# Mixer A's third output projection spread over two heads, with its multiplies, its last transposes and its set-up moved in the order of issue

## What was changed

- The third output projection (job of head 6) is planned with half of its work in head 6 and half in head 7, where it stands beside the fourth. At the end of head 6 only the projection of head 7 is drained. Before a group of head 7 is transposed into the buffer that the third output projection still reads, that projection is carried past the tiles of this group.
- The multiply by the bias stands in the iteration of its own pair, after half of the filler's share (with the other half behind it), and no longer at the end of the iteration before.
- The last group's transposes of head 7 are issued in the MLP's first quarter, after four of its steps, ahead of the rest of the fourth output projection.
- In layer 0's first projection, normalization runs up to three tiles ahead of the group that is projected, and the lambda arithmetic on VectorE and ScalarE is issued there; its two small matrix products and what follows them stay behind the bias table.

```diff
--- before.py
+++ after.py
@@ -421,8 +421,10 @@
     k.op(DVE, lambda: nc.vector.tensor_copy(gsubT[:], PS[1][:, 72:74]), [PB[1]], [lamB])
 
 
+    lrowB = Buf("lrow")
+
     def late_init():
-        lB = Buf("lrow")
+        lB = lrowB
         k.op(DVE, lambda: nc.vector.memset(one1, 1.0), [], [lB])
         lv = lrow.rearrange("p (l q t d) -> p l q t d", l=2, q=2, t=2)
         pv = lpr.rearrange("p (a d) -> p a d", a=4)
@@ -437,6 +439,9 @@
             k.op(DVE, lambda: nc.vector.tensor_scalar(lsc[:, 8 + lj:9 + lj], lsc[:, 8 + lj:9 + lj], l0, 1.0 / SQEPS, ALU.subtract, ALU.mult),
                  [lB], [lB])
             k.op(DVE, lambda: nc.vector.tensor_scalar(gsubT[:, lj:lj + 1], gsubT[:, lj:lj + 1], 1.0 - l0, None, ALU.mult), [misc, lamB], [lamB])
+
+    def late_init2():
+        lB = lrowB
         k.op(PE, lambda: nc.tensor.matmul(PS[0][:, 0:2], one1, lsc[:, 8:10], start=True, stop=True), [lB], [PB[0]])
         k.op(PE, lambda: nc.tensor.matmul(PS[1][:, 0:48], one1, prow, start=True, stop=True), [lB, misc], [PB[1]])
         k.op(DVE, lambda: nc.vector.tensor_copy(lamb[:, :, 2:3], PS[0][:, 0:2].unsqueeze(2)), [PB[0], lamB], [lamB])
@@ -842,9 +847,9 @@
             return ARENA[:, o:o + 8 * w].rearrange("p (c f) -> p c f", c=8)[:, :, (t - t0) * 128:(t - t0) * 128 + R]
         return f
 
-    def make_need(gl, stream):
+    def make_need(gl, stream, ahead=0):
         def need(g):
-            for t in (range(4 * g, 4 * g + 4) if g < 4 else [16]):
+            for t in (range(4 * g, min(4 * g + 4 + ahead, NT)) if g < 4 else [16]):
                 while t not in ndone.get(gl, ()):
                     next(stream)
         return need
@@ -855,12 +860,20 @@
         arena_barrier(BKN + [BCK, ONESB], OTK + [junk2B])
         k.op(DVE, lambda: nc.vector.memset(Vall_ap(0, 0, NVT)[:, :, 128:129], 1.0), [], VB[0])
         k.mark(f"A{li} proj0")
-        drain(proj_A(j, 0, make_need(li, stream)))
+        need = make_need(li, stream, 3 if li == 0 else 0)
+        if li == 0:
+            base = need
+
+            def need(g):
+                base(g)
+                if g == 4:
+                    late_init()
+        drain(proj_A(j, 0, need))
         drain(stream)
         arena_barrier(HNall, otA_all)
         if li == 0:
             build_E()
-            late_init()
+            late_init2()
             arena_barrier(fa_init, TB + OPB)
             arena_barrier([flipB, ERB], QTB[1:2] + KTB[1] + VB[1])
         k.op(DVE, lambda: nc.vector.memset(Vall_ap(1, 0, NVT)[:, :, 128:129], 1.0), [], VB[1])
@@ -917,10 +930,19 @@
                     return
                 credit[0] -= c
 
-        def drain_bg():
-            while bgq:
-                step_bg()
+        passed = set()
+
+        def drain_bg(only=None):
+            for e in [e for e in bgq if only is None or e[3] == only]:
+                drain(e[0])
+                bgq.remove(e)
+            mid[0] = False
             credit[0] = 0.0
+
+        def pass_group(gi):
+            for e in [e for e in bgq if e[3] == 6]:
+                while not all(t in passed for t in groups_A[gi]["tiles"]):
+                    next(e[0])
 
         def emit_qk(n):
             h, gi, _, _, subs = steps[n]
@@ -1031,6 +1053,8 @@
                      [OPB[r], fb["d"]], [OTK[r]])
 
             def s5():
+                if h == 7:
+                    pass_group(gi)
                 bank = bg_bank()
                 pbf = PS[bank].bitcast(BF16)
                 for qi in range(G):
@@ -1041,11 +1065,11 @@
                      [PB[bank], lamB], [OTA[h % 3][gi]])
                 done[(h, gi)] = True
             n = it[0]
-            pending.append((n + 1, sw, r))
+            pending.append((n + 1, sw, r, False))
             for qi in range(G):
-                pending.append((n + 1, lambda qi=qi: sq(qi), r))
+                pending.append((n + 1, lambda qi=qi: sq(qi), r, False))
             for d, f in ((2, s3), (2, s3b), (3, s4), (4, s5)):
-                pending.append((n + d, f, r))
+                pending.append((n + d, f, r, d == 4 and h == 7 and gi == len(groups_A) - 1))
 
         def run_pending(n):
             for x in sorted([x for x in pending if x[0] <= n], key=lambda x: x[0]):
@@ -1054,9 +1078,9 @@
 
         def add_jobs(h):
             if h + 1 < 8:
-                bgq.append([proj_A(j, h + 1), PROJ_A_NS, 0.0])
+                bgq.append([proj_A(j, h + 1), PROJ_A_NS, 0.0, "proj"])
             if h % 2 == 0 and h >= 2:
-                bgq.append([oproj_A(j, h // 2 - 1, lambda t: (h - 1, grp_of_tile[t]) in done, None), OPROJ_NS, 0.0])
+                bgq.append([oproj_A(j, h // 2 - 1, lambda t: (h - 1, grp_of_tile[t]) in done, passed.add if h == 6 else None), OPROJ_NS, 0.0, h])
             if h == 7:
                 ns = norm_stream(4 + li, list(range(8)), mhT3(0), lambda t: mhTB, 8192, 4, None, lambda: hTB + HNall, [mhTB])
 
@@ -1064,14 +1088,14 @@
                     emit_sq(t)
                     if t < 10:
                         next(ns, None)
-                bgq.append([oproj_A(j, 3, lambda t: (7, grp_of_tile[t]) in done, after), OPROJ_NS, 0.0])
+                bgq.append([oproj_A(j, 3, lambda t: (7, grp_of_tile[t]) in done, after), OPROJ_NS, 0.0, h])
 
         def last_of_head(p):
             return p == P - 1 or phead[p + 1] != phead[p]
 
         def fill_plan(h):
             ps = [p for p in range(P) if phead[p] + (1 if last_of_head(p) else 0) == h]
-            tot = 1.04 * ((PROJ_A_NS if h + 1 < 8 else 0) + (OPROJ_NS if (h % 2 == 0 and h >= 2) or h == 7 else 0))
+            tot = 1.04 * ((PROJ_A_NS if h + 1 < 8 else 0) + OPROJ_NS * {2: 1.0, 4: 1.0, 6: 0.5, 7: 1.5}.get(h, 0.0))
             w = {p: sum(act_ns[n] for n in pairs[min(p + 1, P - 1)]) for p in ps}
             lo = {p: 1800.0 if (p > 0 and pend_[p - 1]) or last_of_head(p) else 0.0 for p in ps}
             a0, a1 = 0.0, 10.0
@@ -1089,8 +1113,6 @@
         for n in pairs[0]:
             emit_qk(n)
             emit_exp(n)
-        for n in pairs[0]:
-            emit_mul(n)
         for p in range(P):
             it[0] = p
             if p == 0 or phead[p - 1] != phead[p]:
@@ -1099,7 +1121,7 @@
                 add_jobs(0)
             if p + 1 < P:
                 if last_of_head(p):
-                    drain_bg()
+                    drain_bg("proj" if phead[p] == 6 else None)
                 for n in pairs[p + 1]:
                     emit_qk(n)
                     emit_exp(n)
@@ -1107,19 +1129,31 @@
                     add_jobs(phead[p] + 1)
             run_pending(p)
             split = len(pairs[p]) == 2 and not (p > 0 and pend_[p - 1])
-            run_bg(plan[p] * (0.5 if split else 1.0))
-            for i, n in enumerate(pairs[p]):
-                if i == 1 and split:
-                    run_bg(plan[p] * 0.5)
-                emit_pv(n)
-            if p + 1 < P:
-                for n in pairs[p + 1]:
+            for i, ns in enumerate([[n] for n in pairs[p]] if split else [pairs[p]]):
+                share = plan[p] * (0.25 if split else 0.5)
+                run_bg(share)
+                for n in ns:
                     emit_mul(n)
+                run_bg(share)
+                for n in ns:
+                    emit_pv(n)
+        drain_bg(6)
+        late = [x for x in pending if x[3]]
+        for x in late:
+            pending.remove(x)
         run_pending(10 ** 9)
         k.mark(f"A{li} tail")
         while not all(t in ndone.get(4 + li, ()) for t in range(8)):
             next(bgq[0][0])
-        return bgq.pop(0)[0] if bgq else iter(())
+        rest_ = bgq.pop(0)[0] if bgq else iter(())
+
+        def carry():
+            for _ in range(4):
+                yield 1
+            for x in late:
+                x[1]()
+            yield from rest_
+        return carry()
 
     def layer_B(li, j, stream):
         arena_barrier(A_bufs + M_bufs, [b for b in B_bufs if b not in hTB and b not in WQB])
```

## What the kernel has to compute

```python
def diff_attn_core(q, k, v, bias, mask, lam):
    s = jnp.einsum('bqhmd,bkhmd->bhmqk', q, k, preferred_element_type=jnp.float32) * (A_DK ** -0.5)
    s = s + jnp.transpose(bias, (2, 3, 0, 1))[None]
    if mask is not None:
        s = jnp.where(mask, s, NEG)
    p = jax.nn.softmax(s, axis=-1)
    a = p[:, :, 0] - lam * p[:, :, 1]  # (B,H,Q,K)
    return jnp.einsum('bhqk,bkhe->bqhe', a.astype(v.dtype), v)

def diff_out(o, subln_g, w_o, lam_init):
    B, S = o.shape[:2]
    o = rms_norm(o, subln_g) * (1.0 - lam_init)
    return o.reshape(B, S, A_V) @ w_o

def sq_relu_mlp(h, w_up, w_down):
    return jnp.square(jax.nn.relu(h @ w_up)) @ w_down
```

## The kernel as it stood

| what | value |
|---|---|
| times of two executions | 3715.75 and 4022.0 us |
| the profiled execution | 3714.73 us |
| its span, slowest core (fastest core) | 3713.5 us (3700.9 us) |
| busy, of the span: TensorE, VectorE, ScalarE, GpSimd | 90%, 52%, 39%, 20% |
| mean granted clock of the slowest core | 0.976 |
| chain that ended last: TensorE, VectorE, issue, ScalarE | 79%, 9%, 6%, 3% |
| TensorE waiting in the first 150 us, line 636 behind line 513 | 23.3 us in 5 waits |
| TensorE waiting in the first 150 us, line 440 behind line 439 | 5.6 us, once |

### Profiler output for the unedited kernel

How to read it: one execution, slowest core, us unless ns; L and a number is a source line. 1 busy time by engine, 2 the same in 40 slices (tenths; PEclk the granted TensorE clock), 3 DMA queues, 4 the chain that set the end, 5 groups by cost and what they waited for, 6 DMA issues and landing times.

```text
span 3713.5 us, 71672 instructions; the slowest of 8 cores (3700.9 to 3713.5 us)
## 1 busy us (share of the span) xinstructions
PE 3356.1 (90%) x24660; PEld 1837.2 (49%) x25016; DVE 1944.4 (52%) x3628; ACT 1462.2 (39%) x3134; POOL 726.6 (20%) x897
## 2 busy tenths in 40 slices
PE   5888887899999989999989888879999989899997
PEld 3556554444444544444456556544444445444443
DVE  4555656454644564454445655664454455544445
ACT  3656566422213662131236565562131246512212
POOL 2222222131303012131132122122131120231100
PEclk9999999999999999999999999989999999999998
DMA  8323331254844005464553233214475610246544
GB/s 168 65 51 57 51 56 34 41 79 59 109 57 70 2 15 80 58 90 64 71 75 63 45 51 56 50 20 68 59 99 69 88 25 4 40 56 88 75 62 134
DMA packets 357029, 232.05 MB, mean 62 GB/s; under 512 B 103307, under 2 KB 315141, under 8 KB 356422
## 3 DMA queue, kind: packets, MB, share of 16 engines
q0 software_dynamic: 267616, 169.11, 35.4%
q1 hardware_dynamic: 89062, 58.34, 5.4%
HBM read 351.78 MB, written 44.84 MB: 107 GB/s over the span
## 4 chain that ended last, share of the span: by engine, by line
PE 79%; DVE 9%; issue 6%; ACT 3%; DMA 2%; POOL 1%; DVEq 0%; SPq 0%; ACTq 0%; POOLq 0%
PE ps L1547 23%; PE ps L1512 22%; PE ps L979 6%; PE ps L676 6%; PE ps L934 4%; PE ps L1257 3%; PE ps L1204 3%; PE ps L636 3%; PE ps L774 2%; PE ps L1381 2%; ACT ARENA L952 2%; DMA RING<-mlp_w_down 1%; DVE X L778 1%; DVE ARENA L964 1%; PE ps L511 1%
## 5 line engine op out<-in xcount | busy, mean ns | idle before, releaser
L1512 PE MATMUL ps<-ARENA,RING 128*128 128x512 bf16 (+1 forms) x5008 | 929.2, 342 | 7.1 <-issue 1.2
L1547 PE MATMUL ps<-RING,ARENA 128*128 128x512 bf16 x4012 | 891.1, 380 | 14.6 <-DVE X L1551 6.9
L1519 ACT ACTIVATE FA<-ps 128x512 f32<-128x512 f32 (+1 forms) x640 | 322.0, 521 | 1288.7 <-PE ps L1512 1230.8
L952 ACT ACTIVATE ARENA<-ps 128x768 bf16<-128x768 f32 (+2 forms) x688 | 560.0, 865 | 441.0 <-PE ps L934 428.7
L1512 PEld LDWEIGHTS ps<-ARENA,RING 128*128 128x128 bf16 x5120 | 431.9, 98 | 484.1 <-issue 14.9
L1521 DVE TENSOR_TENSOR ARENA<-FA 128x512 bf16<-128x512 f32 (+1 forms) x640 | 414.7, 665 | 483.7 <-ACT FA L1519 448.0
L1547 PEld LDWEIGHTS ps<-RING,ARENA 128*128 128x128 bf16 x4096 | 399.5, 98 | 489.2 <-issue 18.3
L1551 DVE TENSOR_TENSOR X<-ps,X 128x512 f32<-128x512 f32 x512 | 354.1, 692 | 487.2 <-PE ps L1547 485.0
L979 PE MATMUL ps<-ARENA 128*128 128x129 bf16 (+1 forms) x4640 | 357.4, 223 | 15.8 <-DVE ARENA L964 12.7
L979 PEld LDWEIGHTS ps<-ARENA 128*128 128x128 bf16 (+1 forms) x4640 | 299.3, 100 | 92.2 <-issue 53.4
L502 POOL TENSOR_TENSOR ARENA<-X,stats 128x1024 bf16<-128x1024 f32 (+1 forms) x119 | 237.1, 1998 | 524.4 <-PE ps L1257 305.5
(11 more groups left out here) (118 smaller groups left out, 2757.2 us busy)
## 6 DMA issues: line engine op xcount, KB each, us to landing
RING<-mlp_w_up POOLq DMA_DIRECT2D x128, 512.0 KB, 7.7
RING<-mlp_w_down POOLq DMA_DIRECT2D x128, 512.0 KB, 12.6
a_k_prompt<-FA SPq DMA_DIRECT2D x128, 128.0 KB, 1.9
a_v_prompt<-FA SPq DMA_DIRECT2D x128, 128.0 KB, 2.0
RING<-a_w_qkv POOLq DMA_DIRECT2D x48, 256.0 KB, 6.1
X<-x_prompt SPq DMA_DIRECT2D x16, 512.0 KB, 17.2
y_prompt<-ARENA SPq DMA_DIRECT2D x16, 512.0 KB, 2.7
ARENA<-b_w_qkv POOLq DMA_DIRECT2D x10, 512.0 KB, 13.9
```

Of the source, the lines that this page charges most:

```text
L952: k.op(ACT, lambda: nc.scalar.activation(out=PTA_ap(i3, nk, c0, c1), in_=src, func=AF.Exp, scale=0.125), [PB[b0], PB[b0 + 1]], [PTA[i3]])
L1512: k.op(PE, lambda: nc.tensor.matmul(PS[bank][:, 0:m1 - m0], RING[:, s, c * 256 + (fc % 2) * 128:c * 256 + (fc % 2) * 128 + 128], ARENA[:, ...
L1519: k.op(ACT, lambda: nc.scalar.activation(out=rel, in_=PS[bank][:, 0:m1 - m0], func=AF.Relu), [PB[bank]], [RELB[rb]])
L1547: k.op(PE, lambda: nc.tensor.matmul(PS[bank][0:R, :], ARENA[:, M_AT + fc * 1088 + lc:M_AT + fc * 1088 + lc + R], RING[:, s, (fc % 2) * 102 ...
```

## A guess before measuring

TensorE was taken to bound the kernel as a whole. The terms, 2 x (4 + 4.5 + 2) + 8 = 29 us, taken as 25 for overlap, bring 3715 to 3690 us, between 3658 and 3722 us.

## On the chip

New time over old: 1.0278, so slower.

The changed kernel is slower: 1.0278 of the time before, 95% interval 1.0265 to 1.0291. Its profiled execution took 3817.39 us (span 3816.1 us) against 3714.73 us. In a good part of the executions the cores of one die, or of both, had a lower granted clock than the rest and took longer; such executions are left out of the ratios here, and such cores of the comparisons.

The account below looks back on a forecast made before the run.

Parts of the forecast that it names:

- The step that failed: Multiply by the bias, both A layers: VectorE empties the filler's banks first; waits only 3.0 us; 2 us saved per layer.
- The rival: Multiply late behind additions, copies in A layers: +0.2 us for some 300 pairs, about 3750 us; over 2% slower: 0.03.
- Half of the projection, 8.7 us, out of head 6: Third output projection, A layers: head 6 ends about 8 us earlier, head 7 gives about 4 back; 4 us net each.
- The late transposes: Head 7's last group's transposes move into the MLP; they wait 5.7 us, mostly in the tail; about 4.5 us per layer.
- The set-up: Once per run: earlier lambda arithmetic removes most of a 5.6 us wait, normalizing ahead perhaps 3 us; 8 us together.
- The sum: Whole kernel: 2 x (4 + 4.5 + 2) + 8 = 29 us saved, taken as 25 for overlap.

## Afterwards

### Why the prediction was wrong

**The main cause, in one number.** Time was lost because the multiply by the bias was issued later on VectorE, behind instructions that wait for TensorE or ScalarE, and TensorE then waits for the multiply. With the multiply alone put back, cores 4 to 7 took 3702.9 to 3709.9 us, where they took 3807.5 to 3816.1 us with the whole change and 3706.7 to 3713.5 us before it. With the multiply alone moved in the kernel before, cores 0 to 3 took 3815.0 to 3823.2 us. The waits of the value products on the multiply and the time move together through five orders of issue (the filler is the other TensorE work put between the attention's own products; a finishing step is a step of an earlier group's normalization):

| order on VectorE | waits on the multiply | time |
|---|---|---|
| multiply at the end of the iteration before, rest of the change kept | 13.7 us | 1.000 of before (means 3710.1 and 3709.8 us) |
| own iteration, both steps ahead of all their filler | 36.6 us | 1.0053 of before |
| own iteration, each step ahead of its own filler | 60.5 us | 1.0101 of before |
| behind half the filler, finishing steps after it | 91.8 us | 1.0204 of before |
| behind half the filler and the finishing steps (the change) | 109.4 us | 1.0278 of before |

The kernel before has 12.5 us. From the changed kernel, taking the filler from ahead of the multiply removes 109.4 - 36.6 = 72.8 us of waits. The remaining 36.6 - 13.7 = 22.9 us go to the finishing steps: in the second row's run 33.6 us of waits stand behind one, in the first row's 10.0 us. From the first row to the last the waits grow by 95.7 us and the mean time by about 101 us.

**The step that failed: "Multiplying behind half of the filler lets VectorE empty the filler's banks first; the waits on that multiply are only 3.0 us in this stretch, so I take 2 us per layer."** The 3.0 us was small because the multiply was issued early: an iteration ahead, so that TensorE still had the next scores and the filler to do before it needed the result. That row measured the old order and could not bound the new one. In the new order the chain is filler on TensorE, copy of its bank on VectorE, multiply on VectorE, value product on TensorE, and the second half of the filler's share is often not there to cover it, as at one place in layer 0 of the changed kernel: the filler's last matmul, a copy of 0.69 us, two multiplies of 0.81 us together, and 1.67 us of idle TensorE. The gain of 4 us for both layers turned into about 97 us more of these waits (12.5 to 109.4).

**The rival was named, and priced too low.** The prediction's strongest way to end slower was just this, the multiply arriving late behind additions and copies; it put 0.2 us on each of some 300 pairs, 60 us, and 3750 us, above the 3722 us where the forecast's own range ended. The wait grew by 97 us, 0.32 us on each of those 300, and it fell on 132 waits of 0.83 us on average. Given a mechanism that could be read from the order of issue, a chance of 0.03 for slower by over 2% was the larger error.

**Half of the projection, 8.7 us, out of head 6: it was not half.** Moving the output projection alone took 10 of its 64 matmuls out of head 6 in layer 0, 2.8 us of TensorE time. The plan cuts the filler of head 6 by half a projection, but the filler is drawn from its jobs by the share of each that is done, so the next head's projection is slowed too, and only its rest is drained at the head's end. By the plan's own constants, 23.5 us for a head's projection, 14.7 us for an output projection and a factor of 1.04, head 6 is granted 1.04 x (23.5 + 7.4) = 32.1 of 38.2 us, 0.84 of both jobs; counted, 54 of 64 matmuls, 0.84, were done by then. The 17.4 us that the forecast used for an output projection came from a trace with 450 of its 512 matmuls; a core with all of them has 153.8/8 = 19.2 us. Head 6 stayed at 84.7 us against 84.0 and head 7 grew by 8.6 us, so the forecast 4 us of gain per layer was not there: this move alone lost about 11 us over the run (3721.0 against 3709.8 us). Why head 7 grew by more than it was given was not settled; its granted clock was lower, 0.84 against 0.89, and no run separates the two.

**The late transposes: right as to the wait.** Forecast 4.5 us per layer; the wait of the transposes on GpSimd fell from 12.6 to 3.0 us over both layers on core 7, 4.8 us per layer. No run moved them alone, so what they gave in time is not shown.

**The set-up: right in sign, too large.** Forecast 8 us once from the earlier lambda arithmetic and normalization. On core 7 the first scores started at 96.01 us after and at 100.89 us before, 4.9 us earlier. The projection's wait on the normalized tiles (25.1 us in the kernel before) fell to 6.3 us, but the tiles' transposes, now issued ahead, wait 7.4 us themselves.

**The sum.** All parts but the multiply were forecast at 25 us together before overlap (8 for the spread, 9 for the transposes, 8 for the set-up); without the multiply's new place the rest of the change took 3710.1 us against 3709.8 us before, no gain. With about 11 us lost by the spread alone, the late transposes and the set-up together would have gained about as much; that is a difference of two runs, not a run of its own.

### What to carry to other kernels

When an instruction moves later in an engine's queue, read what then stands ahead of it and what each of those waits for: a copy that empties a matmul's bank, put ahead of an operand of the next matmul on the same engine, ties the two engines into one chain. A small wait in the old trace says that the old order hid the latency, not that the latency is small. And count what a change really moves: a plan that grants half of a job's time moves half of the job only if the scheduler spends the cut on that job.

### What the runs showed that was not expected

A finishing step that is itself only 0.16 us long stood ahead of a TensorE wait of 1.09 us: with each step's multiply ahead of its own filler, VectorE stood 1.13 us idle on it, waiting for ScalarE's sums, with the multiply next in its queue. The spread of the output projection lost its 11 us without more idle TensorE time: on one core idle time was 328.9 against 329.9 us, and the same matmuls took 15.1 us longer, at a clock of 0.971 against 0.978. In the changed kernel core 7 also spent 36.7 us more of busy TensorE time on the same 25,016 matmuls, at a mean granted clock of 0.969 against 0.977; this is not a necessary part of the loss, since the run with the finishing steps behind the multiply had clocks of 0.973 to 0.977 and still took 1.0204 of the time before.
